# Moving the changeover between two load orders into the middle of one pair of experts

### Which function is being tuned?

```python
D_MODEL = 1024; SEQ = 256; N_EXPERTS = 32; TOP_K = 4; D_EXPERT = 1024

def moe(h, w_router, b_router, w_gate_up, b_gate_up, w_down, b_down):
    logits = hf @ w_router + b_router
    top_logits, top_idx = lax.top_k(logits, TOP_K)
    top_w = jax.nn.softmax(top_logits, axis=-1)
    ...
    def expert_block(args):            # for every expert, over its tokens
        tok, wts, e = args
        xb = hf[tok]
        gu = jnp.dot(xb, w_gate_up[e]) + b_gate_up[e]       # w_gate_up[e]: 1024 x 2048, 8 MB
        glu = jnp.minimum(gu[:, ::2], SWIGLU_LIMIT)
        lin = jnp.clip(gu[:, 1::2], -SWIGLU_LIMIT, SWIGLU_LIMIT)
        act = glu * jax.nn.sigmoid(SWIGLU_ALPHA * glu) * (lin + 1.0)
        y = jnp.dot(act, w_down[e]) + b_down[e]             # w_down[e]: 1024 x 1024, 4 MB
        return y * wts[:, None]
    ...
```

### Which lines change?

The iteration of pair 8 is taken out of the second loop and written out. For its first expert (16) loads 0 to 2 of expert 18 are issued before loads 3 to 5 of expert 17; for its second (17) loads 3 to 5 of expert 18 are issued before loads 0 to 2 of expert 19. The loads, their buffers and their waits are the same.

```diff
             with sp.Fori(0, CATCH_UP) as m:        # CATCH_UP = 8, as before
                 for p in range(2):
                     first_of_second(2 * m + p, p)
                     rest_of_next(2 * m + p, p)
 
-            with sp.Fori(CATCH_UP, final) as m:
+            first_of_second(2 * CATCH_UP, 0)
+            rest_of_next(2 * CATCH_UP, 0)
+            rest_of_next(2 * CATCH_UP + 1, 1)
+            first_of_second(2 * CATCH_UP + 1, 1)
+
+            with sp.Fori(CATCH_UP + 1, final) as m:
                 for p in range(2):
                     rest_of_next(2 * m + p, p)
                     first_of_second(2 * m + p, p)
             rest_of_next(2 * final, 0)
```

### Where does the old version spend its time?

One profiled execution on the slowest core, in us unless ns is written; L12 is line 12 of the kernel. 1 busy time (PEld: TensorE's weight loads), 2 busy tenths in 40 slices (PEclk: granted clock), 3 DMA queues, 4 the chain that ended last, 5 costly groups with the idle time before them and its releaser, 6 DMA issues.

```text
span 1230.6 us, 15276 instructions
## 1 busy us (share of the span) xinstructions
PE 1150.7 (94%) x6011; PEld 537.4 (44%) x6011; DVE 445.4 (36%) x822; ACT 226.9 (18%) x339; POOL 20.8 (2%) x41
## 2 busy tenths in 40 slices
PE   3999999998999999989998999999999989999996
PEld 2877889985333333323332333333333333333332
DVE  3337746573323333222322232323333222323233
ACT  4245643442010110101010101010110101010001
POOL 0000010001000000000000000000000000000000
PEclk9999999998999999989999999999999999999999
DMA  9998665687999999999999999899999999999994
GB/s 328 373 332 324 222 206 169 245 319 297 386 428 429 429 428 427 429 429 428 428 430 428 427 429 430 364 429 428 430 428 427 429 430 428 428 430 428 428 427 188
DMA packets 57622, 471.30 MB, mean 383 GB/s; under 512 B 5841, under 2 KB 7066, under 8 KB 30970
## 3 DMA queue, kind: packets, MB, share of 16 engines
q1 hardware_dynamic: 54520, 468.23, 92.4%
q10 hardware_dynamic: 3074, 2.68, 0.7%
HBM read 469.83 MB, written 1.06 MB: 383 GB/s over the span
## 4 chain that ended last, share of the span: by engine, by line
PE 69%; DMA 25%; DVE 2%; ACT 2%; issue 1%; SPq 1%; DVEq 0%; POOL 0%; POOLq 0%; ACTq 0%
PE ps L908 27%; DMA expert<-in_w_gate_up 24%; PE ps L703 17%; PE ps L946 12%; PE ps L879 4%; PE ps L852 3%; PE ps L618 1%; PE ps L834 1%; DMA stage<-in_w_in 1%; PE ps L929 1%; ACT r_work L1150 1%; PE ps L895 0%; DVE r_v L1587 0%; SPq L452 0%; PE ps L631 0%
## 5 line engine op out<-in xcount | busy, mean ns | idle before, releaser
L908 PE MATMUL ps<-expert,r_work 128*64 128x512 f32 x2048 | 458.5, 603 | 30.8 <-DMA expert<-in_w_gate_up 29.9
L908 PEld LDWEIGHTS ps<-expert,r_work 128*64 128x64 f32 x2048 | 146.1, 139 | 328.3 <-issue 281.8
L946 PE MATMUL ps<-expert,r_work 128*64 128x512 f32 x1024 | 226.8, 595 | 11.4 <-ACT r_work L1150 11.4
L1578 DVE TENSOR_SCALAR r_v<-ps 128x512 f32<-128x512 f32 x32 | 22.1, 692 | 437.1 <-PE ps L908 437.1
L1146 ACT ACTIVATE r_v<-r_v 128x512 f32<-128x512 f32 x32 | 20.1, 630 | 721.7 <-DVE r_v L1578 721.7
L946 PEld LDWEIGHTS ps<-expert,r_work 128*64 128x64 f32 x1024 | 77.6, 137 | 140.1 <-issue 131.8
L703 PE MATMUL ps<-x_hi,w_hi 128*128 128x256 f32 x352 | 102.6, 291 | 6.6 <-DVE x_lo L1243 6.6
L1249 DVE TENSOR_TENSOR w_lo<-stage,w_hi 128x2048 fp32r<-128x2048 f32 x36 | 82.5, 2291 | 68.9 <-ACT w_hi L1006 68.9
L703 PE MATMUL ps<-x_lo,w_hi 128*128 128x256 f32 x352 | 100.5, 285 | 0.0
L703 PE MATMUL ps<-x_hi,w_lo 128*128 128x256 f32 x352 | 100.4, 285 | 0.0
L1600 DVE TENSOR_TENSOR r_work<-ps,r_gb 64x512 f32<-64x512 f32 x64 | 44.1, 689 | 150.1 <-PE ps L946 149.6
(11 more groups left out here) (206 smaller groups left out, 852.3 us busy)
## 6 DMA issues: line engine op xcount, KB each, us to landing
expert<-in_w_gate_up SPq DMA_DIRECT2D x128, 2048.0 KB, 23.7
expert<-in_w_down SPq DMA_DIRECT2D x64, 2048.0 KB, 18.8
stage<-in_w_in SPq DMA_DIRECT2D x26, 1024.0 KB, 5.8
stage<-in_w_ada SPq DMA_DIRECT2D x16, 1024.0 KB, 7.0
ada_first<-in_w_ada SPq DMA_DIRECT2D x16, 512.0 KB, 12.2
stage<-in_w_o_attn SPq DMA_DIRECT2D x4, 1024.0 KB, 8.3
stage<-in_w_merge SPq DMA_DIRECT2D x4, 1024.0 KB, 5.8
stage<-in_w_out_conv SPq DMA_DIRECT2D x2, 1024.0 KB, 5.7
```

What stands on the lines that cost most here:

```text
L908: mm = pe.matmul(ps[CAP * g:CAP * g + CAP, j, :], xg[:, 2 * (k % 4) + k // 4, :], buf[:, col:col + 512], start=False, stop=(k == KD - 1))
L946: mm = pe.matmul(ps[CAP * half:CAP * half + CAP, 6, :], aT[:, ch, CAP * g:CAP * g + CAP], expert[n][:, col:col + 512], start=(q == 0), sto ...
```

### How fast was the old version?

| | before |
|---|---|
| median of three runs | 1232.63 us |
| the profiled execution's own time / its span | 1232.6 us / 1230.6 us |
| TensorE (PE) busy | 1150.7 us, 94% of the span |
| granted TensorE clock, mean | 0.984 |
| expert loads for gate and up | 128 of 2048.0 KB, median 23.7 us from issue to landing |
| expert loads for down | 64 of 2048.0 KB, median 18.8 us from issue to landing |
| DMA traffic, slices 12 to 39 of 40 | 427 to 430 GB/s in all but one |
| DMA traffic, slice 26 | 364 GB/s |
| GB/s over the whole span | 383 |
| PE matmuls of gate and up that waited for a load | 29.9 us in 20 waits |

### What did the forecast say?

From slice 12 on, loads were taken to bound the kernel, with TensorE waiting. Filling the 4.7 us hole less a new 1.2 us gap wins 3.5 us: 1232.6 - 3.5 = 1229.1 us, between 1227.8 and 1232.0.

### What happened to the run time?

Change in run time: -0.28%.

The kernel now takes 1229.08 us (median of 14 runs, 1227.2 to 1232.55) against 1232.78 us before (14 runs beside them, 1231.0 to 1235.34). The ratio is 0.9972, with a 95% interval of 0.9963 to 0.998: 3.5 us less, between 2.5 and 4.6.

The account below looks back on a forecast made before the run.

Parts of the forecast that it names:

- bridge the 4.7 us: At 785 us: loads 0 to 2 of expert 18, issued between 763.5 and 770.5 us, fill the 4.7 us hole.
- A second gap of 1.2 us: Queue empty at 814.3 us, load 4 of expert 18 issued at 813.91, traffic back at 815.5: 1.2 us lost.
- 1.6 us from an issue to full traffic: At the gap near 814 us: traffic restarts 1.6 us behind the issue at 813.91, at 815.5.
- the queue was forecast to last just long enough: One expert later: the queue lasts to 844.9 us and the issue is due at 842.70, which just suffices.
- forecast to land 0.1 us before it is needed: Load 3 of expert 17, behind three others: lands at about 801.9 us, needed by TensorE at 802.0.
- The feared case: Load 3 of expert 17 lands late; gaps at 814, 843 and later sum to 7 us: 1235 us; slower, chance 0.04.

### Why was the prediction right?

**Main cause.** The loads of expert weights keep the DMA engines at 428 GB/s, and the kernel before lets them stand still once: at 785 us the queue was empty, because the next load in program order waited for a down buffer, and the six slices of 1 us from there lack 4.7 us of transfer. The change gives the queue three loads whose buffers were already free, and 1.1 us of lacking transfer are left, at 814 us. The difference, 3.6 us, reaches the end in full: the medians fell by 3.7 us, from 1232.78 to 1229.08, and the ratio of 0.9972 makes it 3.5. That the median met the forecast of 1229.1 us to a few hundredths is luck, as the times bound the gain only to 2.5 to 4.6 us; the traces are what bears out its parts. With the new order kept and only a wait added that puts a hole of 4.5 us back at 814 us, the kernel took 1232.33 us, a ratio of 0.9994 to the kernel before, and the gain was gone.

**The hole is filled by loads that can go out, at any later place in the program.** That loads 0 to 2 of expert 18 would be issued between about 763 and 770 us and bridge the 4.7 us held: the traffic of the changed kernel shows no break at 785. One load of 2 MB, 4.89 us long, is by the times enough for the gain: with one of the three moved, the kernel took 1229.57 us (median of five).

**Why the hole costs time though TensorE waits for no load in it.** A pair of experts takes TensorE 54.7 us (in the kernel before, from the down products of expert 16 at 784.20 to those of expert 18 at 838.88), and its 12 loads take 12 x 4.89 = 58.7 us. TensorE's lead over its loads is therefore used up in either kernel: it waits for one again from 937.55 us on before and from 992.20 us on after the change, and from there the loads set the end.

**A second gap of 1.2 us.** It was forecast from the issue of the load that waits for expert 17's first down buffer (813.9 us) and the end of the queue's work (814.3 us), with 1.6 us from an issue to full traffic. It came out at 1.1 us, at the same place. One expert later the queue was forecast to last just long enough, to 844.9 us against 844.3: from 820 to 900 us the traffic of the changed kernel lacks less than 0.1 us.

**TensorE is all but not held up.** Load 3 of expert 17, which now stands behind three others, was forecast to land 0.1 us before it is needed. It was issued at 775.4 us and landed 25.6 us later, at 801.0; its first product was due at 790.77 + 10.47 = 801.2. One weight load waited for it, with 0.70 us of idle time instead of the usual 0.29, and the 64 products of expert 17 took 13.99 us against 13.95 before. Later in the run it is still the loads that bound: the chain of waits goes through one in every pair from 969 us to the end.

**Why the place of the changeover counts.** Where the order changes over, the queue of the kernel before has only loads 3 to 5 of the next expert left to issue, and loads 4 and 5 need down buffers. On the first expert of a pair TensorE comes to its down products late: it first waits for load 3 and then does the scatter products of the pair before, which add its results to the tokens (last 16 matmuls of gate and up at 772.57 us, down at 784.20, 11.6 us later). On the second it has no scatter there (last 16 matmuls from about 802.0, down at 810.08, 8.1 us) and didn't wait for load 3 either. From the down products of expert 16 (784.20) to those of expert 17 (810.08) TensorE takes 25.88 us, while the queue has six loads to move, 6 x 4.89 = 29.34 us. One expert later the queue is therefore 3.5 us better off: 4.7 - 3.5 = 1.2 us, and 1.1 were measured. With the changeover a whole pair later, on a first expert again, the hole came back at 842 us with 6.3 us (1.7 of them from a fall of TensorE's clock, below) and the kernel took 1233.82 us, so later is not better in itself.

**What the other side would have needed.** The feared case was that this load lands late, holds TensorE up and lengthens the gaps behind it. It did not come about, but the margin of 0.2 us is narrow, and none of the runs put more loads ahead of it to see what lateness costs. The gaps grew by another way: with only one load moved, in an execution in which TensorE's clock had just fallen and cost it 2.9 us, 4.1 us of transfer were lacking where 1.1 were expected. That delay stood ahead of all the moved loads and is none of their making.

**A wait holds up all that stands behind it.** At 785 us in the kernel before, the DMA engines stand still though TensorE had freed the buffers of loads 0 to 2 of expert 18 by 770.5 us: those loads stand behind an unmet wait in program order. The Trainium skill, "DMA: Bandwidth & Descriptors", section "Anatomy of one DMA — SWDGE (gpsimd) path", says that a semaphore wait takes place on the issuing sequencer before dispatch, while the DMA engines just consume their queues. The trace of these SyncE issues agrees: the slices from 785 to 788 us carry 16, 16 and 0 GB/s, and the load that waited is issued at 788.02.

**What an empty queue costs.** In the kernel before, the traffic from 780 to 800 us in slices of 0.5 us was:

```profile
GB/s 393 393 492 459 459 295 426 492 459 393 33 0 33 0 0 0 0 98 360 33 197 393 459 459 295 459 393 524 426 393 361 426 492 492 459 328 426 426 492 426
```

The load issued at 788.02 us moves its first bytes in the slice from 788.5. Full traffic is reached only near 791, so an empty queue costs some 1.7 us after the issue (the slices from 788 to 791 carry 49, 197 and 295 of 429 GB/s, 1.3 of 3 us); the forecast took 1.6. The Trainium skill, "DMA: Bandwidth & Descriptors", section "Latency and other measured facts", gives about 600 ns to the first byte of such a load, and the trace agrees with 0.5 to 1.0 us.

### What carries over to other kernels?

Where transfers bound the kernel, look for the one slice in which the traffic falls below its plateau: the time that it lacks is the most that can be won there, however busy every engine looks and wherever the chain of waits runs. One queue in program order stops at the first wait that isn't met, so at each point where the order of its issues changes, put first the loads whose buffers are already free, and check the queue's remaining work in us against the moment at which the next wait is met. Check also that the load pushed back still lands before it is needed: here 0.2 us were left. Then follow the sum on: closing one gap brings the queue's end forward for the next wait, and a second gap of 1.1 us, and, once that was closed too, one of 0.5 behind it, came up in that way.

### What was not expected?

TensorE's clock feeds back into the traffic. In the kernel with one load moved, the granted clock (the figure behind the five engines, ahead of the DMA share and GB/s) was low for the 7 us behind a wait of 3.78 us for a load; windows of 740 to 771, 771 to 778 and 778 to 786 us:

```profile
740.00:771.00 31.00, 26.93 (x132) 8.85 (x128) 7.27 (x16) 3.60 (x4) 0.00 (x0) 0.99 1.01 428
771.00:778.00 7.00, 6.57 (x17) 1.86 (x18) 0.01 (x1) 0.00 (x0) 0.00 (x0) 0.56 1.00 426
778.00:786.00 8.00, 7.56 (x34) 2.96 (x36) 5.65 (x8) 2.30 (x3) 0.00 (x0) 1.00 1.01 428
```

0.56 of full speed over the window means that it stood at the lower of its two levels, 1.2 GHz, for most of it, and the 16 matmuls took 6.51 us instead of 3.65. In the kernel with the changeover a pair later the same happened behind a wait of 3.78 us at 830 us (5.35 us, clock 0.72 from 830 to 836). While loads are queued such a slip costs nothing. In the kernel before, the same 16 matmuls of three pairs before the changeover were:

```profile
655.11 5.35 PE L908 MATMUL ps<-expert,r_work 128*64 128x512 f32 x16 [3.79 <-DMA expert<-in_w_gate_up]
713.85 5.35 PE L908 MATMUL ps<-expert,r_work 128*64 128x512 f32 x16 [2.13 <-DMA expert<-in_w_gate_up]
772.57 3.65 PE L908 MATMUL ps<-expert,r_work 128*64 128x512 f32 x16 [2.12 <-DMA expert<-in_w_gate_up]
```

They start 58.7 us apart, the time of 12 loads, whether the clock fell or not: the slip is taken out of the next wait. Just ahead of a changeover it lengthens the hole by as much, 1.7 us in the kernel with the changeover a pair later. The length of the wait alone doesn't tell whether the clock falls: behind 2.13 us it did at 713.85, behind 2.12 us it didn't at 772.57. Whether these slips make up the spread of some 4 us between executions of one kernel was not tried.
